# Attention bias tables as one rounded product on two halves of the rows, and a reordered start of the program

**Profiler page.** The page is one execution under the profiler, slowest core; times in us unless marked ns, Lnnn a source line. Parts: engine busy times, 40 slices in busy tenths (PEclk is TensorE's granted clock), DMA queues, the critical chain, the costliest instruction groups (busy, mean ns, idle before and its releaser), DMA issues.

```text
span 1516.8 us, 24876 instructions
## 1 busy us (share of the span) xinstructions
PE 1492.7 (98%) x10688; PEld 1361.0 (90%) x10688; DVE 1106.8 (73%) x1171; ACT 771.6 (51%) x872; POOL 474.9 (31%) x288
## 2 busy tenths in 40 slices
PE   8999999999999999999999999999999998999997
PEld 6899999988888999999888889989888897988886
DVE  6656666788777647666888666977887568788863
ACT  6433453666543334544666447356664444566642
POOL 2204400145698508000254733002443000134410
PEclk9999999999999999999999999999999999999999
DMA  7575444555556564366455444334555534355552
GB/s 255 183 234 181 139 158 177 190 178 188 181 189 257 193 231 158 137 232 250 170 192 195 153 170 151 137 115 167 193 178 179 199 118 140 125 181 195 181 187 76
DMA packets 48489, 269.72 MB, mean 178 GB/s; under 512 B 11483, under 2 KB 14811, under 8 KB 19452
## 3 DMA queue, kind: packets, MB, share of 16 engines
q1 hardware_dynamic: 48380, 268.13, 50.2%
HBM read 261.30 MB, written 6.82 MB: 177 GB/s over the span
## 4 chain that ended last, share of the span: by engine, by line
PE 93%; DVE 4%; DMA 1%; ACT 1%; issue 0%; SPq 0%; DVEq 0%; ACTq 0%
PE gemm L561 36%; PE gemm L590 33%; PE aux L590 16%; DVE w_lo L1420 1%; DMA raw<-in_weights 1%; PE aux L612 1%; PE aux L561 1%; PE gemm L671 1%; ACT w_hi L1048 1%; PE aux L788 0%; PE gemm L986 0%; PE gemm L673 0%; PE aux L648 0%; PE aux L661 0%; PE aux L684 0%
## 5 line engine op out<-in xcount | busy, mean ns | idle before, releaser
L1420 DVE TENSOR_TENSOR w_lo<-raw,w_hi 128x2048 fp32r<-128x2048 f32 (+3 forms) x246 | 575.3, 2342 | 188.2 <-ACT w_hi L1048 185.3
L1048 ACT ACTIVATE w_hi<-raw 128x2048 fp32r<-128x2048 f32 (+3 forms) x246 | 457.2, 1859 | 321.3 <-PE gemm L561 189.1
L561 PE MATMUL gemm<-x_two,w_hi 128*128 128x256 f32 x1952 | 355.1, 284 | 0.0
L561 PEld LDWEIGHTS gemm<-x_two,w_hi 128*128 128x128 f32 x1952 | 304.3, 192 | 0.7
L561 PE MATMUL gemm<-x_two,w_lo 128*128 128x256 f32 x976 | 276.1, 283 | 0.0
L590 PE MATMUL gemm<-x_two,w_hi 128*128 128x512 f32 x672 | 234.6, 399 | 0.0
L2121 POOL TENSOR_TENSOR tmp<-tmp 128x512 f32<-128x512 f32 x24 | 40.4, 1682 | 489.0 <-ACT tmp L1075 471.3
L561 PEld LDWEIGHTS gemm<-x_two,w_lo 128*128 128x128 f32 x976 | 187.0, 192 | 0.0
L590 PE MATMUL gemm<-y_two,w_hi 128*128 128x512 f32 x528 | 185.3, 396 | 0.0
L590 PE MATMUL gemm<-x_two,w_lo 128*128 128x256 f32 x672 | 174.9, 281 | 0.0
L2241 POOL TENSOR_TENSOR cv<-cv,rstd 128x512 f32<-128x512 f32 x44 | 116.2, 2641 | 182.2 <-ACT cv L1127 182.2
(11 more groups left out here) (373 smaller groups left out, 2741.9 us busy)
## 6 DMA issues: line engine op xcount, KB each, us to landing
raw<-in_weights SPq DMA_DIRECT2D x222, 1024.0 KB, 4.8
raw<-in_weights SPq DMA_DIRECT2D x16, 768.0 KB, 4.3
raw<-in_weights SPq DMA_DIRECT2D x8, 512.0 KB, 4.5
raw<-in_weights SPq DMA_DIRECT2D x4, 576.0 KB, 3.6
s_inputs<-s_made SPq DMA_DIRECT2D x1, 2048.0 KB, 10.1
s_outputs<-s_cw SPq DMA_DIRECT2D x1, 2048.0 KB, 12.1
s_v<-s_inputs SPq DMA_DIRECT2D x1, 2048.0 KB, 9.7
s_cw<-s_outputs SPq DMA_DIRECT2D x1, 2048.0 KB, 10.8
```

The lines of the kernel that those rows point to most:

```text
L561: mm = pe.matmul(out, lhs, rhs, start=fresh and m == 0, stop=end and m == 2, skip_group_check=True)
L1048: me.give(act.activation(w_hi[i % SPL][:, 0:n], raw[i % RAW][:, 0:n], ACT.Copy), w_hi_ready)
L1420: me.give(v.tensor_tensor(w_lo[i % RAW][:, 0:n], raw[i % RAW][:, 0:n], w_hi[i % SPL][:, 0:n].bitcast(F32), ALU.subtract), w_lo_ready)
```

**Old kernel.**

| what | value |
|---|---|
| time, median of 3 | 1520.1 us |
| the profiled execution: time, span | 1518.61 us, 1516.8 us |
| PE busy | 1492.7 us, 98% |
| DVE, ACT, POOL busy | 1106.8, 771.6, 474.9 us |
| granted TensorE clock, whole span | 0.997 |
| chain that ended last | PE 93%, DVE 4%, DMA 1%, ACT 1% |
| DMA from 17 to 26 us | 319 GB/s, busy share 0.93 |
| DMA, fastest 1.5 us slice of that stretch | 438 GB/s |
| `hot` as loaded | 99.0 KB |
| `w_lo` of block 4 (blocks count from 0) made on DVE | 28.51 to 30.80 us |

**Computes.**

```python
# _token_mixer, first block
u, q, k, v, g_pool, g_attn = jnp.split(xn @ w_in, SPLITS, axis=-1)
...
    logits = logits + bias.astype(jnp.float32)[None, :, None, :]
    logits = jnp.where(valid[None, None], logits, NEG_INF)
```

**Patch.** The bias weights are split into a float32r part and the rest. The first goes to rows 0 to 63 of `relw`, the second to rows 64 to 127, and `hot` holds its rows twice, so that one float32r product of 128 rows gives the table. `hot` is loaded as float32 and copied to float32r on GpSimd. Masked places get -2^100 in place of -1e30. At the beginning of the program, ScalarE squares parts 1 and 2 of x directly behind their feeds, and the first half of the second block is split ahead of the feed of the last part, on ScalarE and on VectorE.

```diff
+MASKED = -float(2 ** 100)
...
-        relw = tile("relw", r_hid + 36 * K, [BUCKETS + 1, HEADS, P])
+        relw = tile("relw", r_hid + 36 * K, [P, HEADS, P], F32R)
...
-        hot = tile("hot", r_att + 2 * K, [BUCKETS + 1, (CLASS + 2) * 2 * NC])
-        relb = tile("relb", r_att + 8 * K, [BUCKETS + 1, HEADS])
+        hot = tile("hot", r_att + 2 * K, [P, (CLASS + 2) * 2 * NC], F32R)
+        hot_f = tile("hot_f", r_att + 10 * K, [P, (CLASS + 2) * 2 * NC])
+        relb = tile("relb", r_att + 8 * K, [P // 2, HEADS])
+        relb_hi = tile("relb_hi", r_att + 8 * K + 64, [P // 2, HEADS], F32R)
...
-            load(hot[:, :], a["onehot"], hot_in)
+            load(hot_f[:, :], a["onehot"], hot_in)
...
-                            pe.wait_ge(hot_in, 16)
+                            pe.wait_ge(hot_ready, 1)
...
             first_feed(1)
+            first_square(1)
             second_half(0)
             first_feed(2)
+            first_square(2)
+            first_half(1)
             first_feed(3)
-            first_half(1)
             second_half(1)
-            for j in range(1, 4):
-                first_square(j)
+            first_square(3)
             split(2)
...
             feed(2, named("norm1.0"), classes=True)
+            first_half(1)
             feed(3, named("norm1.0"), classes=True)
-            first_half(1)
             second_half(1)
...
                 v.wait_ge(relb_in, 16)
+                me.give(v.memset(relb[BUCKETS:P // 2, :], 0.0))
+                me.settle()
                 me.give(v.memset(relb[BUCKETS:BUCKETS + 1, :], 1.0))
                 me.settle()
-                me.give(v.tensor_copy(relw[:, :, :], relb[:, :].rearrange("p (h o) -> p h o", o=1)
-                                      .to_broadcast([BUCKETS + 1, HEADS, P])), relb_ready)
+                me.give(v.tensor_copy(relb_hi[:, :], relb[:, :]))
+                me.settle()
+                wide = [x.rearrange("p (h o) -> p h o", o=1).to_broadcast([P // 2, HEADS, P])
+                        for x in (relb[:, :], relb_hi[:, :].bitcast(F32))]
+                v.tensor_copy(relw[0:P // 2, :, :], wide[1])
+                me.give(v.tensor_tensor(relw[P // 2:P, :, :], wide[0], wide[1], ALU.subtract), relb_ready)
...
             sum_squares()
+            g.wait_ge(hot_in, 16)
+            me.give(g.tensor_copy(hot[:, :], hot_f[:, :]), hot_ready)
...
-    hot = np.zeros((BUCKETS + 1, (CLASS + 2) * n), np.float32)
+    hot = np.zeros((P, (CLASS + 2) * n), np.float32)
...
-        hot[BUCKETS, o * n + np.nonzero(~ok)[0]] = NEG
+        hot[BUCKETS, o * n + np.nonzero(~ok)[0]] = MASKED
+    hot[P // 2:] = hot[:P // 2]
```

More of the change, by code:

```diff
@@ L386, in two_blocks_kernel @@
         sq_ready, ms_ready, rms_ready = sem("sq_ready"), sem("ms_ready"), sem("rms_ready")
-        relb_ready, tab_ready, tab_copied = sem("relb_ready"), sem("tab_ready"), sem("tab_copied")
+        relb_ready, hot_ready, tab_ready, tab_copied = sem("relb_ready"), sem("hot_ready"), sem("tab_ready"), sem("tab_copied")
         dt_ready, th_ready, mag_ready, red_ready = sem("dt_ready"), sem("th_ready"), sem("mag_ready"), sem("red_ready")
```

**Estimate beforehand.** The prediction took the first 60 us as bounding: block 4's load and splits until rstd, then PE without rest. Sum: +0.7 - 2.7 - 1.0 - 1.8 x 0.75 + 0.9 = -3.4 us, likeliest 1516.7 us, range 1514.4 to 1519.4.

**After the run.** Change in run time: -0.30%.

The changed kernel took 1514.43 us (median of 8 runs, 1512.24 to 1515.64), the kernel before 1518.53 us in its 8 runs beside it: ratio 0.9970, 95% interval 0.9961 to 0.9979. That is 4.1 us less, 0.3%. Where a change counts as faster or slower only beyond 2%, this is "same". The profiled execution took 1514.35 us, its span is 1512.5 us.

A forecast was written before the change was run, and what follows sets the result against it.

The forecast's parts named there:

- the price of the larger `hot` load: In the queue ahead of block 4: `hot` growing from 99 to 384 KB costs 0.7 to 0.9 us, rstd 0.7 us later.
- nothing after 60 us takes the gain back: After 60 us: the whole 3.4 us gain stays, as PE is alone on the chain there.
- The tables get 2.7 and 1.0 us shorter: Bias tables on PE's path: first from 3.63 to 0.9 us, second's eight narrow products from 1.98 to about 1.0 us.
- The half clock behind the first table goes: 48 products behind the first table: 12.74 us should become 10.94, saving 1.8 us, weighted by 0.75.
- no sooner: Start of the kernel: block 4 is still asked for at 16.22 us, so PE waits for rstd as before.
- The new start gives nothing: First 60 us: third block ends near 29 us, but PE then waits for rstd as before; gain nothing.
- PE's longer wait for rstd may bring a half clock: Ahead of rstd: PE's idle time grows to about 4 us; an even chance of a clock dip, counted as +0.9 us.

**Why the prediction had the direction right, and which of its steps failed.**

The main cause of the 4.1 us is the bias tables: with them alone changed the kernel took 1512.58 us against 1518.02, ratio 0.9962. On PE's path they save 5.7 us: 2.7 in the first table (3.63 to 0.91 us), 1.1 in the second (1.98 to 0.84), and 1.9 in the 48 products behind the first table (12.74 to 10.88), where the clock no longer stands at half. The new start takes part of that back: alone it made the kernel slower, 1520.77 us, ratio 1.0019.

The step that failed is the price of the larger `hot` load: it was to put rstd, and with it PE, off by 0.7 us, and no run shows such a delay. Beside it, what the two half-clock stretches cost and give back was sized too small, and the claim that nothing after 60 us takes the gain back did not hold in the profiled execution. The nearness of the sum to the result is in part luck, for these misses have different signs.

The forecast was 1516.7 us, that is 3.4 us less than 1520.1. Of the 2.3 us between it and the measured 1514.43 us, 1.6 us are the kernel before itself, which took 1518.53 us in the runs beside the changed one; the move was 4.1 us and not 3.4. The time lies at the very lower edge of the range, 1514.4 to 1519.4. The forecast also gave "faster" 0.52 and "same" 0.42; its own sum of 3.4 us is 0.2% of 1520, and the measured ratio of 0.9970 is "same" where faster means beyond 2%. The steps:

- *The tables get 2.7 and 1.0 us shorter.* Right: 2.72 and 1.14 us. A float32r product of 512 columns takes 0.23 us at full clock, in the blocks as in the table, and a float32 one took 3.63 / 4 = 0.91 us, four times as much. The Trainium skill says so too (FP8 and Floating Point Precision, "TensorE Precision Notes": true FP32 goes through the array in 4 passes); this case's rows agree at 512 columns, while of the 128 columns of the second table a product costs 0.84 / 8 = 0.11 us against 0.25, less than half and not a quarter.
- *The half clock behind the first table goes, at a chance of 3 in 4.* It went, with 1.86 us, so the term was short by 0.5 us. What the forecast named as its cause was products "on 33 rows in float32". Of the two it was the rows, as far as one trace and ten timed runs show: with float32 tables on 128 rows the 48 products took 10.89 us, and the kernel took 1515.86 us against 1518.02, 2.2 us less, near the 1.85 us of the clock and the 0.4 us of slightly shorter tables.
- *The `hot` load of 384 instead of 99 KB puts rstd off by 0.7 us.* This step failed. Block 4, the weight block whose splits stand ahead of rstd, took 10.3 and 10.5 us from asking to landing in the two kernels with the small load, and 10.0, 10.1, 10.5 and 10.8 us in the four with the large one. The queue moved more in the same time: from 17 to 26 us 319 GB/s before, and 325 and 347 GB/s with the large load and the old start; 369 GB/s with the small load and the new start, and 404 and 383 GB/s with the large one. What lets it do so stays open. Nor was block 4 asked for "no sooner": it was at 15.52 us in place of 16.22, and rstd ended at 31.54 us, 0.94 us sooner than before. That can't be put down to the change either. The changed kernel and the one that fills PE's wait for rstd are the same program up to that wait, at about 29 us; block 4 was asked for at 15.52 and 16.43 us in them and landed at 25.60 and 26.42 us. So executions differ by 0.8 us there, as much as the term.
- *The new start gives nothing, and PE's longer wait for rstd may bring a half clock, an even chance, 0.9 us.* The first half was right: PE's waits ahead of rstd got shorter, and its wait for rstd grew from 0.4 to 2.7 us, not to the 4 us that were forecast. The second was sized too small: the half clock came in both traces with the new start and an unfilled wait (2.7 and 3.0 us), and block 3, the 24 products behind that wait, took 6.87 and 7.09 us instead of 5.47, 1.4 to 1.6 us more. With the wait filled by products that nothing reads it took 5.47 us again, in one trace; the time, 1513.48 us and ratio 0.9969, can't show 1.4 us. The Trainium skill (TensorE: Matmul & The Clock Gate, "What's actually happening") has a hardware block that sets the clock "based on how busy the PE has been recently"; the trace agrees, with 0.50 granted behind the 2.7 us wait and 1.00 when it was filled. Behind the products on 33 rows it differs: PE had not waited there, and 0.50 was granted all the same.
- *Nothing after 60 us takes it back.* This failed in the profiled execution: of 5.17 us of lead, 1.0 us went at 476 us. The weight blocks whose splits stand ahead of the second layer's rstd came only 3.6 us sooner than before, so PE, 5.2 us ahead, waited 0.83 us. From the sum of squares to the turned rstd it took 8.27 us there, 7.28 us before, and 7.3, 7.3, 7.6 and 7.8 us in the four other kernels. Whether the sooner PE makes this more frequent stays open.

The sum, in the profiled execution: -0.9 (rstd, chance) + 1.6 (half clock from the wait on, 1.4 of it in block 3) - 3.9 (tables) - 1.9 (half clock behind the table) + 1.0 (second layer) = -4.1 us. The spans differ by 4.3 us; the other 0.2 us stay open.

**What to carry to other kernels.**

Where PE already waits for something at the end of a stage, making its work ahead of that wait quicker only lengthens the wait, and behind a wait of some 3 us the clock can stand at half, which cost 1.4 to 1.6 us here: look first at the chain, here a weight block asked for at 16 us, and move what ends last. The products on 33 rows cost more than their own time: price what stands behind such products too, from the granted clock of the stretch. A forecast of a few microseconds needs several executions for its DMA terms, since block 4 landed 0.8 us apart in two programs that are the same up to there.

**What the runs showed of the hardware that was not expected.**

- Four float32 products on 33 rows with PE busy throughout (3.63 us, no wait) were followed by half clock in both traces that have them (0.50 granted at 44 to 46 us). Such products on 128 rows (3.43 us) were not, in one trace. Whether the rows that are given or those that are not zero count was not tried.
- A second stretch at half clock stands between 1281 and 1290 us, in the attention of the last layer, in four of the six traces, the kernel before and the changed one among them. It isn't there with the tables alone, nor with the new start alone:

The stretch in the kernel before:

```profile
1284.00:1288.00 4.00, 2.27 (x9) 2.12 (x9) 1.72 (x6) 1.09 (x5) 0.00 (x0) 0.65 0.00 0
```

and with the tables alone:

```profile
1284.00:1288.00 4.00, 4.00 (x32) 3.84 (x31) 3.50 (x10) 2.09 (x7) 0.00 (x0) 1.00 0.00 0
```

What the stretch costs can be read off two products that add squares over the rows, ahead of it and behind it: from 1224.77 to 1324.21 us in the kernel before, 99.4 us, and 98.0 us in the two traces without the stretch, 99.5 to 99.7 us in the three others with it. So it costs some 1.5 us, a good part of what the whole change is worth.
- The time of one and the same kernel goes with its mean granted clock. Of the 20 executions of the kernel before, the six at 0.994 took 1519.3 to 1520.3 us, the seven at 0.997 or 0.998 took 1515.8 to 1517.7 us.
- With the tables alone changed, a stretch at half clock came at 18 us, behind PE's wait of 2.0 us for the first half of the second block. It cost nothing that counts, as PE had to wait for rstd until 32 us anyway (the stretch in that kernel):

```profile
18.00:20.00 2.00, 2.00 (x6) 1.60 (x5) 0.37 (x2) 1.88 (x2) 1.92 (x2) 0.50 1.00 409
```

- A load four times as large (384 in place of 99 KB) ahead of block 4 put its landing off by nothing that could be seen: 10.0 to 10.8 us from asking to landing with it, 10.3 and 10.5 us without.
